# Where the second half of v is gathered and summed for the last sixteen expert slots

## The diff under test

The last sixteen slots (112 to 127) are gathered as u with the first half of v, and sixteen gathers of the other halves follow. Those of slots 112 to 119 land in the free end of their place; those of 120 to 127 land in the u part of the places of slots 120 to 123, two in each, once the dots there are done. VectorE sums the second halves of slots 112 to 119 by itself, TensorE those of 120 to 127 behind the gate's first high products, and one addition joins the two. The diagonals grow from 7 to 16 and lie in a part of the weight buffer that is free by then. On TensorE the wait for the split gate weights moves behind the first-half products, and the turning of the second half of x2 moves behind the first group of low products.

```diff
--- before.py
+++ after.py
@@ -1649,10 +1649,10 @@
             return ctx.semaphore(f"{name}_{what}")
 
         two = range(2)
-        RING, QUAD, DIAGONALS = 8, 4, 7
-
-        LATE, SINGLE = SLOTS - RING, 16
-        V_BY_PE = {0: range(LATE, SLOTS - 1), 1: range(LATE, LATE + 4)}
+        RING, QUAD, DIAGONALS = 8, 4, 16
+
+        LATE, SINGLE = SLOTS - 2 * RING, 16
+        V_BY_PE = {0: range(LATE, SLOTS - 1), 1: range(LATE + RING, SLOTS)}
         IDLE = 1
 
         AHEAD = 2
@@ -1684,7 +1684,7 @@
         neg_top = sb("neg_top", [P, PEER_HEADS])
         gate, denom, scale = sb("gate", [P, SLOTS]), sb("denom", [P, PEER_HEADS]), sb("scale", [P, PEER_HEADS])
         hidden, active = sb("hidden", [P, SLOTS]), sb("active", [P, SLOTS])
-        diagonal = sb("diagonal", [P, DIAGONALS, P])
+        diagonal = stream.fifth[:, KD // 2:, :].rearrange("p a (b t) -> p (a b) t", t=P)
         x1_squares, x2_squares = sb("x1_squares", [P, 2]), sb("x2_squares", [P, 2])
         ple, gated = flat(stream.fifth[:, 0:2, :]), flat(stream.fifth[:, 2:4, :])
 
@@ -1700,7 +1700,16 @@
                       (1, slice(HALF // 2, HALF), flat(score_acc[:, 0, :, :])))
 
         gathered = [sem(f"gathered{r}") for r in range(RING)]
-        v1_gathered = [sem(f"v1_gathered{r}") for r in range(RING)]
+        v1_gathered = [sem(f"v1_gathered{late}") for late in range(SLOTS - LATE)]
+
+        def late_v(slot, half):
+
+            late = slot - LATE
+            if half == 0 or late < RING:
+                return rows[:, slot % RING, D + half * HALF:D + (half + 1) * HALF]
+            r, place = divmod(late - RING, 2)
+            return rows[:, r, place * HALF:(place + 1) * HALF]
+
         (turned, turn_kept, queried, query_kept, scored, score_kept, inverted, rooted, root_ready, routed, topped, summed, gate_split, gate_rest, x_high, x_rest,
          exped, dotted, activated, weighted, diagonal_made, multiplied, ple_made, ple_kept, x2_made, x1_squared, x2_squared, x2_inverted,
          x2_rooted, x2_root_ready, gate_made, opened, finished, chain) = (
@@ -1744,10 +1753,12 @@
                                         bass.IndirectOffsetOnAxis(ap=expert[:, slot:slot + 1], axis=0)
                                         ).then_inc(gathered[r], 16)
             for slot in range(LATE, SLOTS):
-                r = slot % RING
-                pool.indirect_dma_start(rows[:, r, D + HALF:], None, a["peer_v1"],
+                if slot - LATE >= RING:
+
+                    pool.wait_ge(dotted, LATE + RING + (slot - LATE - RING) // 2 + 1)
+                pool.indirect_dma_start(late_v(slot, 1), None, a["peer_v1"],
                                         bass.IndirectOffsetOnAxis(ap=expert[:, slot:slot + 1], axis=0)
-                                        ).then_inc(v1_gathered[r], 16)
+                                        ).then_inc(v1_gathered[slot - LATE], 16)
 
         @block.tensor
         def _(pe):
@@ -1765,12 +1776,13 @@
 
                 pe.wait_ge(diagonal_made, slot + 1)
                 if half == 1:
-                    pe.wait_ge(v1_gathered[slot % RING], 16)
-                mm = pe.matmul(expert_acc[:, half, :], diagonal[:, slot % DIAGONALS, :],
-                               rows[:, slot % RING, D + half * HALF:D + (half + 1) * HALF],
+                    pe.wait_ge(v1_gathered[slot - LATE], 16)
+                mm = pe.matmul(expert_acc[:, half, :], diagonal[:, slot % DIAGONALS, :], late_v(slot, half),
                                start=False, stop=(slot == V_BY_PE[half][-1]))
                 if slot == V_BY_PE[half][-1]:
                     mm.then_inc(summed, 1)
+                elif half == 0 and slot < SLOTS - RING:
+                    mm.then_inc(multiplied, 1)
 
             def open_gate(part, k, x):
 
@@ -1838,25 +1850,25 @@
                 if n in ASKED:
                     scores(ASKED[n])
             pe.wait_ge(ple_kept, 1)
-            pe.wait_ge(gate_rest, len(PIECES))
             pe.wait_ge(score_kept, PEER_HEADS)
             first, last = range(KD // 2), range(KD // 2, KD)
             for slot in V_BY_PE[0]:
                 keep_warm()
                 add_late(slot, 0)
-            for slot in V_BY_PE[1][:-1]:
-                add_late(slot, 1)
+            pe.wait_ge(gate_rest, len(PIECES))
             turn_x2(0)
-            add_late(V_BY_PE[1][-1], 1)
             pe.wait_ge(x_high, 1)
             for part in range(len(GATE_PARTS)):
                 for k in first:
                     open_gate(part, k, x_hi)
-            turn_x2(1)
+            for slot in V_BY_PE[1]:
+                add_late(slot, 1)
             pe.wait_ge(x_rest, 1)
             for part in range(len(GATE_PARTS)):
                 for k in first:
                     open_gate(part, k, x_lo)
+                if part == 0:
+                    turn_x2(1)
             pe.wait_ge(x_high, 2)
             pe.wait_ge(x_rest, 2)
             for part in range(len(GATE_PARTS)):
@@ -1907,8 +1919,6 @@
                 act.activation(hidden[:, first:end], hidden[:, first:end], ACT.Gelu_apprx_tanh).then_inc(activated, 1)
                 act.wait_ge(weighted, n + 1)
                 for slot in slots:
-                    if slot > V_BY_PE[0][-1]:
-                        break
                     if slot >= DIAGONALS:
                         act.wait_ge(multiplied, slot - DIAGONALS + 1)
                     act.activation(diagonal[:, slot % DIAGONALS, :], const.identity, ACT.Copy,
@@ -2045,19 +2055,22 @@
 
             def add_late(slot, half):
 
-                if half == 1:
-                    dve.wait_ge(v1_gathered[slot % RING], 16)
-                part_cols = slice(half * HALF, (half + 1) * HALF)
-                so_far = x2[:, part_cols]
-                if slot == V_BY_PE[half][-1] + 1:
-                    dve.wait_ge(summed, half + 1)
-                    so_far = expert_acc[:, half, :]
-                ins = dve.scalar_tensor_tensor(out=x2[:, part_cols], in0=rows[:, slot % RING, D + half * HALF:D + (half + 1) * HALF],
-                                               scalar=active[:, slot:slot + 1], in1=so_far, op0=ALU.mult, op1=ALU.add)
-                if slot < SLOTS - 1:
-                    link(ins)
+                part_cols, weight = slice(half * HALF, (half + 1) * HALF), active[:, slot:slot + 1]
+                if half == 0:
+                    dve.wait_ge(summed, 1)
+                    dve.scalar_tensor_tensor(out=x2[:, part_cols], in0=late_v(slot, 0), scalar=weight, in1=expert_acc[:, 0, :],
+                                             op0=ALU.mult, op1=ALU.add).then_inc(x2_made, 1)
+                    return
+                dve.wait_ge(v1_gathered[slot - LATE], 16)
+                if slot == LATE:
+                    link(dve.tensor_scalar(x2[:, part_cols], late_v(slot, 1), weight, None, ALU.mult))
                 else:
-                    ins.then_inc(x2_made, 1)
+                    link(dve.scalar_tensor_tensor(out=x2[:, part_cols], in0=late_v(slot, 1), scalar=weight, in1=x2[:, part_cols],
+                                                  op0=ALU.mult, op1=ALU.add))
+
+            def finish_x2():
+                dve.wait_ge(summed, 2)
+                dve.tensor_tensor(x2[:, HALF:], x2[:, HALF:], expert_acc[:, 1, :], ALU.add).then_inc(x2_made, 1)
 
             def keep_rest_of_x2(half):
                 blocks = slice(half * KD // 2, (half + 1) * KD // 2)
@@ -2098,9 +2111,11 @@
                     ROUTE[piece](later)
             dve.wait_ge(weighted, len(ROUNDS))
             add_late(SLOTS - 1, 0)
-            for slot in range(V_BY_PE[1][-1] + 1, SLOTS):
+            for slot in range(LATE, LATE + RING):
+                if slot == LATE + RING // 2:
+                    keep_rest_of_x2(0)
                 add_late(slot, 1)
-            keep_rest_of_x2(0)
+            finish_x2()
             dve.wait_ge(x2_squared, 2)
             make_mean(x2_squares, 1)
             dve.reciprocal(inverse[:, 1:2], mean[:, 1:2]).then_inc(x2_inverted, 1)
```

## What the kernel has to compute

```python
def block(args):
    hb, ib, gb = args
    u = jnp.take(u_tab, ib, axis=0)
    act = jnp.einsum('thkd,td->thk', u, hb).astype(jnp.float32)
    act = (jax.nn.gelu(act) * gb).astype(hb.dtype)
    v = jnp.take(v_tab, ib, axis=0)
    return jnp.einsum('thk,thkd->td', act, v).astype(hb.dtype)
...
x = x + peer(rms_norm(x, norm_ffn_g[i]), w_peer_q[i], peer_sub_keys[i], peer_u[i], peer_v[i])
ple_gate = jax.nn.sigmoid(rms_norm(x, norm_ple_g[i]) @ w_ple_gate[i])
x = x + ((p[i] @ w_ple[i]) * ple_gate).astype(x.dtype)
```

## The kernel as it stood

| | us |
|---|---|
| time, median of 3 | 931.85 (927.88 to 967.68) |
| the profiled execution's own time | 904.51 |
| its span on the slowest core, 2 | 903.0 |
| spans of the eight cores | 895.5 to 903.0 |
| busy on core 2: TensorE, VectorE, ScalarE, GpSimd | 770.8, 567.3, 283.9, 209.7 |
| gathers of whole rows (L1736), 120 calls, mean of one | 1.155 |
| dots (L2038), 128 calls, mean of one | 1.225 |

### Its profile

The page is one execution under the profiler, slowest core; times in us unless marked ns, Lnnn a source line. Parts: engine busy times, 40 slices in busy tenths (PEclk is TensorE's granted clock), DMA queues, the critical chain, the costliest instruction groups (busy, mean ns, idle before and its releaser), DMA issues. The chain is left out here.

```text
span 903.0 us, 10188 instructions; the slowest of 8 cores (895.5 to 903.0 us)
## 1 busy us (share of the span) xinstructions
PE 770.8 (85%) x3098; PEld 508.0 (56%) x3098; DVE 567.3 (63%) x1006; ACT 283.9 (31%) x503; POOL 209.7 (23%) x190
## 2 busy tenths in 40 slices
PE   7999999999999999999974867697768776577687
PEld 6778888888888856657764324242434333232235
DVE  5578685765757537667947665555646565585564
ACT  6253331312213035767721121121212121222423
POOL 0315320110200000000003423443243342344360
PEclk9999999999999999999998979989879899979799
DMA  7741154301110489969998999999999999999992
GB/s 224 181 132 35 48 163 108 87 24 48 47 48 1 129 260 300 325 202 321 340 347 291 331 343 344 332 332 335 330 335 331 342 334 344 335 322 318 339 333 93
DMA packets 32054, 212.93 MB, mean 236 GB/s; under 512 B 4624, under 2 KB 6256, under 8 KB 13184
## 3 DMA queue, kind: packets, MB, share of 16 engines
q0 software_dynamic: 20448, 138.04, 45.9%
q1 hardware_dynamic: 11408, 74.23, 25.9%
q10 hardware_dynamic: 144, 0.00, 0.0%
HBM read 211.69 MB, written 0.57 MB: 235 GB/s over the span
## 5 line engine op out<-in xcount | busy, mean ns | idle before, releaser
L1834 PE MATMUL peer_expert_acc<-peer_rows,peer_diagonal 128*128 128x512 f32 x480 | 248.6, 678 | 97.1 <-ACT peer_diagonal L1914 97.1
L1736 POOL DMA_INDIRECT peer_rows<-in_peer_uv,peer_expert x120 | 138.6, 1155 | 473.1 <-DVE peer_expert L1986 239.5
L1834 PEld LDWEIGHTS peer_expert_acc<-peer_rows,peer_diagonal 128*128 128x128 f32 x480 | 102.5, 219 | 235.9 <-issue 235.9
L2038 DVE SCALAR_TENSOR_TENSOR peer_rows<-peer_rows,peer_h 128x1024 f32<-128x1024 f32 x128 | 154.8, 1225 | 108.3 <-DMA peer_rows<-in_peer_uv,peer_expert 101.3
L1907 ACT ACTIVATE peer_hidden<-peer_hidden 128x4 f32<-128x4 f32 (+1 forms) x44 | 9.0, 204 | 282.8 <-DVE peer_rows L2038 282.8
L407 PE MATMUL banks<-split_input,prefix_w_hi 128*128 128x512 f32 x320 | 89.3, 399 | 3.9 <-ACT split_input L651 1.6
L407 PE MATMUL prefix_odd_banks<-split_input,prefix_w_hi 128*128 128x512 f32 x320 | 90.2, 404 | 0.0
L802 DVE SCALAR_TENSOR_TENSOR prefix_conv<-prefix_padded,prefix_taps,prefix_conv 128x1024 f32<-128x1024 f32 x60 | 82.0, 1367 | 6.3
L407 PEld LDWEIGHTS banks<-split_input,prefix_w_hi 128*128 128x128 f32 x320 | 59.2, 189 | 19.3 <-issue 5.9
L407 PEld LDWEIGHTS prefix_odd_banks<-split_input,prefix_w_hi 128*128 128x128 f32 x320 | 60.2, 190 | 15.8 <-issue 2.0
L407 PE MATMUL prefix_odd_banks<-split_input,prefix_w_lo 128*128 128x512 f32 x160 | 50.8, 399 | 0.0
(11 more groups left out here) (377 smaller groups left out, 1119.3 us busy)
## 6 DMA issues: line engine op xcount, KB each, us to landing
stream<-in_w_stream SPq DMA_DIRECT2D x19, 2048.0 KB, 13.0
prefix_w_raw<-in_w_xbc SPq DMA_DIRECT2D x20, 512.0 KB, 3.8
fifth<-in_w_stream SPq DMA_DIRECT2D x4, 2048.0 KB, 12.6
prefix_staging<-in_x_t SPq DMA_DIRECT2D x8, 512.0 KB, 6.2
prefix_staging<-in_w_xbc SPq DMA_DIRECT2D x4, 512.0 KB, 9.5
prefix_staging<-scratch_own_sum POOLq DMA_DIRECT2D x4, 512.0 KB, 5.0
early_chunk<-in_w_stream SPq DMA_DIRECT2D x1, 2048.0 KB, 10.5
apart<-in_w_stream SPq DMA_DIRECT2D x1, 2048.0 KB, 16.4
```

The costliest lines, as they stand in the source:

```text
L1736: pool.indirect_dma_start(rows[:, r, :], None, a["peer_uv"], bass.IndirectOffsetOnAxis(ap=expert[:, slot:slot + 1], axis=0)).then_inc(gath ...
L1834: mm = pe.matmul(expert_acc[:, half, :], diagonal[:, slot % DIAGONALS, :], rows[:, slot % RING, D + half * HALF:D + (half + 1) * HALF], st ...
L2038: dve.scalar_tensor_tensor(out=u, in0=u, scalar=1.0, in1=h[:], op0=ALU.mult, op1=ALU.mult, accum_out=hidden[:, slot:slot + 1]).then_inc(do ...
```

## Forecast, written ahead of the run

GpSimd's issuing of sixteen small gathers was to replace full DMA engines as the limit: x2 at 893.5 instead of 889.83, 3.7 us later, less 0.3 for early low products, net about 3 us slower: 935 us, range 926 to 945.

## On the chip

Slower: a run takes 0.94% more time than it did.

| | before | after |
|---|---|---|
| time, median | 905.6 us (903.6 to 967.68, 10 executions) | 913.75 us (911.31 to 948.75, 10 executions) |
| the profiled execution's own time | 904.51 | 911.45 |
| its span on the slowest core | 903.0 (core 2) | 909.9 (core 4) |
| median span of the eight cores | 900.65 | 907.85 |

The ratio is 1.0094, 95% interval 1.0074 to 1.0114: by the ratio, slower by 8.5 us of 905.6. The two profiled executions differ by 6.9 us (904.51 and 911.45), and the median spans of their cores by 7.2. Three executions of the kernel before had been known ahead of the forecast, and their median was 931.85; over ten it is 905.6.

The account below looks back on a forecast made before the run.

Parts of the forecast that it names:

- GpSimd becomes the limit of the gathers: End of the gather phase: sixteen small gathers, 1.67 or 1.25 us apart, put the last call at 889.4, x2 3.7 us later.
- the call waits for the dot: GpSimd's small gathers: a call meeting a VectorE dot ends 0.82 us after it; a free call costs 0.95 us.
- only one product of 0.5 us and one addition follow the last landing: Last landing to x2: one product (0.5 us), one addition (0.75) and handovers, 1.55 us in all.
- the forecast's handovers: Between the last landing and x2: some 0.3 us beside the product and the addition.
- The clock: Rival, last gate products: TensorE idles, its clock falls, their 8 us take twice as long, 943 us; slower by over 2%: 0.06.
- 0.3 us of low products would come out of the end: Gate after x2: some low-part products have already run by then, worth 0.3 us.
- The level: Time of the kernel before that the forecast started from: 931.85 us, the median of three executions.

## Review

### Why the prediction was right about the side and wrong about the size

**Measured cause.** The change made the kernel 0.94% slower (8.5 us of 905.6) because it put two things of nearly the same length between the last dot (VectorE's product of a gathered row with h, summed) and x2 (the sum that the gate products wait for), and either alone holds x2 within 1 us of where it is. One is TensorE, in series: 3.5 us until its first high gate product, 5.9 us of these products in the median core, as its granted clock had fallen to about half, and then eight second-half products in a row (7.1 us); before the change it had four of them, ahead of the gate. The other is GpSimd: sixteen small gathers, whose last bytes land at 890.4 us and not at 883.1. From the last dot to the end of the span it takes 31.0 us and took 20.8; the last dot itself comes 3.6 us earlier. With the last eight gathers left out that stretch is 30.1, with seven of the eight products left out 31.5, with both left out 24.0. With the same work in another order, whole rows for slots 112 to 119 and the eight products ahead of the high gate products, it is 27.2, and 30.4 with the whole rows alone. The pair of runs and their combination is what shows two limits; each run alone would have pointed at only one of them.

**That GpSimd becomes the limit of the gathers: right.** The forecast priced a call at 0.95 us plus 0.30 between calls, 1.67 apart under VectorE's dots, and put the last landing 7.4 us later. It came 7.3 us later (883.1 to 890.4), with the DMA engines at 0.69 where they had been full. That the figures agree so well is luck. In the median core the first small gather came 0.7 us earlier and not 3, the fifteen intervals summed to 21.7 us and not 23.4, and from the last call's start to the last bytes it took 2.9 us and not 2.55; the errors cancelled.

**That the call waits for the dot: right, again in the trace.** The forecast had a call that meets a dot end 0.82 us after the dot. In the changed kernel a call that began at 870.45 ended at 872.23, and the dot beside it at 871.42: 0.81 us later, as in the kernel before. The page "SBUF — State Buffer" of the Trainium skill (Who interferes with whom) says that VectorE and GpSimd share one pair of ports as an exclusive lock, and that a VectorE instruction with two SBUF inputs contends with a GpSimd instruction that reads SBUF. The trace fits it: the dot has two such inputs, the call takes its row numbers from SBUF, and the longest of such calls took 1.99 us, 1.0 more than a free one. No run took the dots away, so that the ports are the reason is not shown; and a call at 882.95 beside an addition with two such inputs at 882.92 (0.75 us) took 0.95, no more than a free one. Free calls are the larger part of the sixteen, and their 1.25 us apart is by itself more than the 0.8 us that 256 KB take at 330 GB/s.

**That only one product of 0.5 us and one addition follow the last landing: this step failed.** In the trace of before four such products took 3.67 us, 0.92 each, as each is two instructions:

```profile
881.23 3.67 PE L1769 MATMUL peer_expert_acc<-peer_rows,peer_diagonal 128*128 128x512 f32 x8 [1.26 <-ACT peer_diagonal L1914]
```

More important, the forecast never asked when TensorE would be free: it took x2 as the last landing plus 1.55 us. That term measured 3.7 us (890.4 to 894.1), and in the core with the longest span TensorE ended its eight products 3.3 us after the data were there. The forecast said x2 3.7 us later; it is 6.8 us later (887.3 to 894.1). With slots 112 to 119 gathered whole the last bytes landed at 881.1 us, nine microseconds earlier, and x2 came at the same 894.1. Even where TensorE had nothing else to do, with seven of the eight products left out, the one that was left started 1.1 us after the last bytes; the forecast's handovers came to 0.3.

**The clock: named as a danger, wrongly placed and priced.** The forecast had the clock fall, as its rival outcome, under the last gate products, at a cost of 8 us. It fell under the first ones, and cost about 2 us: they took 5.9 us, and 3.8 with idle products added, which held the clock at 1.00. What came ahead of the fall was as forecast: products one at a time, with pauses in which TensorE waited for slots whose gathers came late. In before the second-half products ran right ahead of the gate and the clock stood at 1.00 there; the change moved them behind. The page "TensorE: Matmul & The Clock Gate" of the Trainium skill (The HAM clock gate) says that the clock depends on how busy TensorE has just been and has only the two levels; the runs agree: the gate's 512-column instructions started 0.23 us apart in before and 0.43 apart in the changed kernel between 883.1 and 886.1. Repairing the clock alone took 0.9 us off the stretch from the last dot to x2, since the products then waited for the gathers.

**That 0.3 us of low products would come out of the end: wrong in sign.** From x2 to the end of the last gate block it took 8.5 us before and 8.9 after. The low products did run ahead, but TensorE then stood idle for 1.29 us, in all cores, until VectorE had the low part of x2's second half. That is 0.35 us more than in the run with slots 112 to 119 gathered whole, whose order on TensorE is the same and whose stretch is 8.5 us; VectorE's mean of the squares starts that much later behind ScalarE, and why is not shown.

**The level.** The forecast started from 931.85 us, the median of three executions, although the profiled execution beside them had taken 904.51. Over ten executions the kernel takes 905.6, so the forecast range of 926 to 945 lay above both kernels. Of the 21 us by which 935 missed 913.75, the level is 26 too much and the difference 5 too little: it contained 3 us, a third of the 8.5 measured by the ratio.

**Still open.** How much of the last dot's 3.6 us is the smaller gathers: with slots 112 to 119 gathered whole 1.3 of it was lost, and the rest may be the longer row of diagonals or spread between executions; no run undid the diagonals alone. In windows of 840 to 845 us the DMA engines of the changed kernel were at 0.53 to 0.98 of their time, in the kernel before at 0.97 or more in all cores, and with those slots gathered whole again at 0.98 or more. So the smaller gathers open that gap; that they keep fewer bytes in flight across a pause is a guess. And no total time shows the 7 us come back: with both limits out the median was 929.50 us against 942.04 of the kernel before beside it, whose executions spread from 923.79 to 969.49.

### What to carry to other kernels

When serial work is shared between engines, add up every engine from the last common event to the joint, in program order: a landing time is only a lower bound if the engine that consumes it is busy with something that was put ahead. When taking away a suspected limit gives nothing, take away the runner-up with it before dropping either: here each alone gave at most 1 us and both gave 7. And splitting a gather doubles its calls: see that the bytes of one call last longer than the call takes to issue.

### What the runs showed of the hardware

- An indirect gather of 128 rows that met no work of VectorE took GpSimd 0.94 to 0.95 us whether a row was 8, 6 or 2 KB, plus 0.30 us to the next; at 2 KB a row that caps the core at 210 GB/s where 330 GB/s had been flowing.
- A fp32 product of 128x128 by 128x512 is two TensorE instructions, 0.86 to 0.88 us at the full clock; eight took 7.03 us in every core of the two runs whose gathers had landed or were left out.
- In the run with one product left, a TensorE that had waited 6.9 us for data came back at the lower clock: 2.05 us for the next product, and the same in six of the eight cores; in the other two it took 1.10. Taking work away from an engine that must wait anyhow made the work that was left slower, and the tail came out no shorter.
- A product that waited for a small gather started 1.1 us after the last bytes had moved (890.4 and 891.5 us, median core).
